# A mixture-of-experts layer on one core: the experts' outputs are written from ScalarE's queue instead of GpSimd's

## The chip, the cores and the metric

One core of one Trainium2 chip runs the program. TensorE (PE) multiplies matrices, VectorE (DVE), ScalarE (ACT) and GpSimd (POOL) do the rest and can issue transfers, and SyncE (SP) issues transfers only. All of them follow their own instruction lists and meet in semaphores. Transfers (DMAs) issued by SyncE and ScalarE belong to the kind that the profile calls hardware_dynamic, those issued by GpSimd to the kind software_dynamic; both kinds run on the core's 16 DMA engines. The metric is the time of one execution on the device, in microseconds.

## What is computed

The program is a two-layer diffusion backbone: 256 context and 512 latent tokens of width 1024 in float32, first an attention layer, then a state-space layer, and behind each a mixture of experts. The part that matters is the latter (`moe_ffn` of the reference, cut):

```python
scores = sigmoid(tok @ w_router)                    # 64 experts, 8 for each token
order = argsort(flat_e)                             # (token, expert) pairs by expert
buf = zeros(...).at[dest].set(tok[stok])            # each expert's tokens in blocks
...
def expert_block(args):
    xb, e = args
    return (silu(xb @ w_gate[e]) * (xb @ w_up[e])) @ w_down[e]
out = lax.map(expert_block, (buf, blk_e))
y = out[dest] * sw[:, None]
routed = segment_sum(y, stok, num_segments=T)
return routed + swiglu(tok, sh_gate, sh_up, sh_down)
```

An expert has 3 MB of weights: w_gate and w_up (1024 x 256) and w_down (256 x 1024), 1 MB each. Layer 0 routes 768 tokens and layer 1 512.

## The kernel before

The (token, expert) pairs, sorted by expert and padded to 64 for each expert's end, are dealt to four runs. A body of the loop takes one piece of 64 rows from each run, as two blocks (u = 0 and 1) of two pieces (h = 0 and 1): a block is 128 rows with two experts' weights. There are four slots for weights in SBUF, slot 2u + h; a slot holds gate, up and down of one expert. When a run's next piece has the same expert as its last, the load is issued but its indices are out of bounds and no weights move. The whole loop is written out for each engine by `body(i, first)`, inside two nested hardware loops, and the order of each engine's instructions is what the code says; the engines wait on semaphores that count blocks.

For block b (slots of u) the work runs so:

- TensorE waits for the weights (`gu_in`), multiplies gate and up at L736 (32 matmuls), picks the next indices (L669), transposes the tokens of block b + 1 and the product h (L233), and multiplies down for block b - 1 at L720 (16 matmuls).
- ScalarE computes the Silu (L1103), copies the transposed tokens (L1105) and copies the first half of block b - 1's output from PSUM to `OS[1 - u]` (L1097). VectorE multiplies h (L1432), makes the gather's and the weights' indices, and copies the second half of the output (L1415).
- GpSimd issues in this order: the gather of tokens for block b + 2 (`gather`, L1764, into `XG[u]`), gate and up of both slots for block b + 2 (`weights`, L1770, semaphore `gu_in`), w_down of both slots of block b + 1 (L1770), and the write of block b - 1's output to memory (`write`, L1800), two DMAs of 64 rows x 1024.

The output of a block in memory is read back by the row gathers after the loop, where each token's eight rows are gathered and mixed by TensorE. For that GpSimd waits, behind the loop, until all writes (`wr0`, `wr1`), gathers and loads have landed. The same semaphores `wr0` and `wr1` tell ScalarE and VectorE that `OS` is free again; each starts with two tiny DMAs into `spare`, which stand in for writes that have not been made.

Of the kernel before, what the change touches and what calls it, by code (L numbers as in the profile page):

```python
# [73 lines left out]
def build(nc, I, O):  # L74
    ctx = ExitStack()
    with ctx:
# [976 lines left out]
        def moe_act(act, A, l):  # L1053
# [38 lines left out]

            def output(u, block, sent):

                act.wait_ge(S(f"dn_mm{l}"), block)
                act.wait_ge(S(f"wr{u}_{l}"), sent)
                act.activation(OS[u][:, 0:512], PS[:, 4, :], ACT.Copy).then_inc(S(f"out_a{l}"), 1)  # L1097

            def body(i, first):
                for u in range(2):  # L1100
                    b = i * 2 + u
                    act.wait_ge(S(f"gu_mm{l}"), b + 1)
                    act.activation(SG[u], PS[:, 2 + u, 0:FE], ACT.Silu).then_inc(S(f"silu{l}"), 1)  # L1103
                    act.wait_ge(S(f"xt_tp{l}"), b + 2)
                    act.activation(XT[1 - u], bank2(0).rearrange("p (j n) -> p j n", j=DC), ACT.Copy).then_inc(S(f"xt_ready{l}"), 1)  # L1105
                    if not (first and u == 0):
                        output(1 - u, b, i * 32 + 32 * u)

            body(0, True)
            with act.Fori(0, -(-most // TURNS)) as q:  # L1110
                with act.If(bodies - q * TURNS > 1):
                    with act.Fori(1, TURNS + 1) as r:
                        i = q * TURNS + r
                        with act.If(bodies - i > 0):
                            body(i, False)
            output(1, act.snap(bodies * 2, min_val=1, max_val=2 * most), act.snap(bodies * 32, min_val=32, max_val=32 * most))
            for n in range(NT):
# [640 lines left out]
        def moe_pool(pool, l):  # L1758
# [21 lines left out]
            for k in range(2):  # L1780
                pool.wait_ge(S(g + f"f_out{k}"), Z(f"f_out{k}") + NT // 2 * 16)
            for u in range(2):
                for h in range(2):
                    pool.dma_start(spare[:, 2 * u + h:2 * u + h + 1], cst[:, 0:1]).then_inc(S(f"wr{u}_{l}"), 16)
            for h in range(2):
# [6 lines left out]
            bodies, most = bodies_of(pool, l)  # L1792

            def write(u, i, outputs):

                pool.wait_ge(S(f"out_a{l}"), outputs)
                pool.wait_ge(S(f"out_v{l}"), outputs)
                for h in range(2):
                    at = pool.snap(bodies * ((2 * u + h) * HB) + i * HB, min_val=0, max_val=(RUNS * most) * HB)
                    pool.dma_start(o_d[l][bass.ds(at, HB), :], OS[u][h * HB:(h + 1) * HB, :]).then_inc(S(f"wr{u}_{l}"), 16)  # L1800

            def body(i, first):
                for u in range(2):
                    b = i * 2 + u

                    pool.wait_ge(S(f"idx_ready{l}"), b + 3)
                    pool.wait_ge(S(f"xt_tp{l}"), b + 1)
                    gather(XG[u], f_d[l], idxg[:, u:u + 1], S(f"xg_in{u}_{l}"))
                    pool.wait_ge(S(f"gu_mm{l}"), b + 1)
                    pool.wait_ge(S(f"widg_ready{l}"), b + 1)  # L1810
                    for h in range(2):
                        weights(("w_gate", "w_up"), 2 * u + h, widg, S(f"gu_in{u}_{l}"))
                    if not (first and u == 0):
                        pool.wait_ge(S(f"dn_mm{l}"), b)
                        pool.wait_ge(S(f"widd_ready{l}"), b)
                        for h in range(2):
                            weights(("w_down",), 2 * (1 - u) + h, widd, S(f"dn_in{1 - u}_{l}"))
                        write(1 - u, i + u - 1, b + 1)

            body(0, True)  # L1820
            with pool.Fori(0, -(-most // TURNS)) as q:
                with pool.If(bodies - q * TURNS > 1):
                    with pool.Fori(1, TURNS + 1) as r:
                        i = q * TURNS + r
                        with pool.If(bodies - i > 0):
                            body(i, False)
            write(1, bodies - 1, pool.snap(bodies * 2 + 1, min_val=1, max_val=2 * most + 1))
            for u in range(2):
# [121 lines left out]
```

## Time and profile before

| | us |
|---|---|
| median of three runs | 3056.65 |
| lowest and highest | 3051.25 and 3070.98 |
| the profiled execution | 3054.02 |
| its span | 3052.3 |
| loop of layer 0, 66 blocks | 798.2 to 1645 |
| loop of layer 1, 48 blocks | 2285.8 to 2946 |

Times in the views are microseconds from the start of the span. A row of the timeline gives the start, the time until the last instruction of the row ended, engine, line, operation, output <- input, the count, and in brackets how long the engine stood idle before and what released it. PE rows merge matmuls; 128x512 f32 x32 is one gate/up group of a block. GB/s is what the DMA engines moved.

### The profile page before, as it was taken

The page shows a single profiled execution, that of the slowest core. Times are in us where ns is not written, and L with a number is a line of the kernel's source. Part 1 is how long each engine was busy: PE and PEld are TensorE (multiplying, and loading weights), DVE is VectorE, ACT ScalarE, POOL GpSimd, SP SyncE. Part 2 cuts the span into 40 slices and gives each one's busy share as a digit, 9 for nine tenths or more (in the row PEclk, how much of TensorE's full clock was granted, in tenths as well). Part 3 has the DMA queues.
Part 4 walks back from the last instruction along what each step waited for, and adds up shares of the span by engine and source line. Part 5 has one row for each costly group of instructions (what it writes and reads, how often), then busy time and mean ns, then how long its engine had stood idle before and what let it go on. Part 6 is the DMA issues. An engine that isn't in the chain of part 4 may idle for free.

```text
span 3052.3 us, 35393 instructions
## 1 busy us (share of the span) xinstructions
PE 2558.4 (84%) x11523; PEld 1160.0 (38%) x11523; DVE 935.1 (31%) x2324; ACT 541.3 (18%) x911; POOL 1293.7 (42%) x1420
## 2 busy tenths in 40 slices
PE   4568989998799999999996967269688989998968
PEld 0134444444333333333332446264343333333323
DVE  4232333325222222222222328920351222222211
ACT  1021222222111111111111145110211111111100
POOL 0000989600266666566666400000014565665553
PEclk9789999999899999999998978689889999999989
DMA  9961962313778988899786945443149999999976
GB/s 339 393 215 60 369 250 91 105 66 147 315 275 299 366 297 308 338 325 354 275 293 228 328 113 172 112 154 98 73 189 371 416 398 342 353 410 401 382 275 224
DMA packets 265184, 802.54 MB, mean 263 GB/s; under 512 B 98190, under 2 KB 111118, under 8 KB 210830
## 3 DMA queue, kind: packets, MB, share of 16 engines
q0 software_dynamic: 145056, 553.88, 48.1%
q1 hardware_dynamic: 120060, 247.78, 23.5%
q8 instruction: 39, 0.64, 0.1%
q14 instruction: 29, 0.24, 0.0%
HBM read 984.40 MB, written 132.61 MB: 366 GB/s over the span
## 4 chain that ended last, share of the span: by engine, by line
PE 62%; DMA 19%; DVE 8%; issue 7%; ACT 1%; POOL 1%; SPq 1%; POOLq 0%; DVEq 0%; ACTq 0%
PE ps L736 20%; DMA sb_ring<-w_up,sb_widg 12%; PE ps L720 9%; PE ps L778 5%; PE ps L233 4%; DMA sb_ring<-ada_w 4%; PE ps L872 4%; PE ps L1024 3%; PE ps L956 2%; PE ps L913 2%; PE ps L994 2%; PE ps L999 2%; PE ps L993 2%; PE ps L685 1%; DVE sb_rows L335 1%
## 5 line engine op out<-in xcount | busy, mean ns | idle before, releaser
L736 PE MATMUL ps<-sb_ring,sb_work 128*64 128x512 f32 x3648 | 851.2, 621 | 104.6 <-DMA sb_ring<-w_up,sb_widg 100.1
L736 PEld LDWEIGHTS ps<-sb_ring,sb_work 128*64 128x64 f32 x3648 | 279.6, 143 | 662.2 <-issue 609.3
L720 PE MATMUL ps<-sb_ring,sb_work 128*64 128x512 f32 x1824 | 416.5, 598 | 2.1 <-DVE sb_work L1415 2.1
L1779 POOL TENSOR_TENSOR sb_work<-sb_work,sb_rows 128x256 f32<-128x256 f32 x10 | 7.7, 766 | 714.7 <-ACT sb_rows L1068 714.7
L1764 POOL DMA_INDIRECT sb_rows<-scratch_f,sb_idxg x118 | 118.3, 1002 | 413.1 <-DVE sb_idxg L1372 402.0
L1770 POOL DMA_INDIRECT sb_ring<-w_gate,sb_widg x228 | 236.2, 1036 | 73.1 <-issue 73.1
L1770 POOL DMA_INDIRECT sb_ring<-w_up,sb_widg x228 | 226.1, 992 | 69.5 <-issue 69.5
L1770 POOL DMA_INDIRECT sb_ring<-w_down,sb_widd x224 | 222.6, 994 | 68.3 <-issue 67.7
L1432 DVE TENSOR_TENSOR sb_work<-sb_work,ps 128x256 f32<-128x256 f32 x114 | 48.0, 421 | 568.6 <-ACT sb_work L1103 568.6
L720 PEld LDWEIGHTS ps<-sb_ring,sb_work 128*64 128x64 f32 x1824 | 120.9, 136 | 212.7 <-issue 199.1
L1380 DVE SCALAR_TENSOR_TENSOR sb_work<-sb_iota_b,sb_work 128x384 bf16<-128x384 bf16 (+1 forms) x236 | 134.3, 569 | 206.4 <-issue 190.2
L1103 ACT ACTIVATE sb_work<-ps 128x256 f32<-128x256 f32 x114 | 43.8, 384 | 866.1 <-PE ps L736 866.1
L1851 POOL TENSOR_TENSOR sb_x<-sb_x 128x512 f32<-128x512 f32 (+1 forms) x48 | 57.5, 1197 | 303.1 <-DMA sb_x<-s_b 299.8
L1415 DVE COPY sb_work<-ps 128x512 f32<-128x512 f32 x114 | 78.8, 692 | 344.0 <-PE ps L720 344.0
L233 PE MATMUL ps<-sb_ident,sb_rows 128*128 128x128 f32 x928 | 133.1, 287 | 10.6 <-DMA sb_rows<-scratch_f,sb_idxg 10.4
L778 PE MATMUL ps<-sb_ring,sb_rows 128*128 128x512 f32 x320 | 140.3, 596 | 0.0
L1105 ACT ACTIVATE sb_work<-ps 128x1024 f32<-128x1024 f32 x114 | 116.8, 1024 | 96.6 <-PE ps L233 96.6
L888 PE MATMUL ps<-sb_ring,sb_csl 128*32 128x512 f32 x384 | 63.0, 788 | 81.9 <-DMA sb_ring<-ada_w 81.9
L233 PE MATMUL ps<-sb_ident,sb_work 128*128 128x128 f32 x376 | 80.1, 323 | 58.9 <-DVE sb_work L1674 53.9
L1800 POOL DMA_DIRECT2D scratch_o<-sb_work x228 | 128.9, 570 | 0.1
L1097 ACT ACTIVATE sb_work<-ps 128x512 f32<-128x512 f32 x114 | 68.1, 597 | 337.0 <-PE ps L720 337.0
L872 PE MATMUL ps<-sb_ring,sb_work 128*128 128x512 f32 x256 | 112.5, 603 | 12.1 <-DMA sb_ring<-w_glu 12.1
(334 smaller groups left out, 3078.2 us busy)
## 6 DMA issues: line engine op xcount, KB each, us to landing
scratch_o<-sb_work POOLq DMA_DIRECT2D x228, 256.0 KB, 8.6
sb_ring<-ada_w SPq DMA_DIRECT2D x24, 2048.0 KB, 14.2
scratch_o<-sb_work SPq DMA_DIRECT2D x34, 1024.0 KB, 4.8
sb_x<-scratch_cc SPq DMA_DIRECT2D x16, 1152.0 KB, 5.2
scratch_w<-sb_x SPq DMA_DIRECT2D x32, 256.0 KB, 2.8
sb_ring<-w_gate SPq DMA_DIRECT2D x8, 1024.0 KB, 11.1
sb_ring<-w_up SPq DMA_DIRECT2D x8, 1024.0 KB, 13.2
sb_ring<-w_down SPq DMA_DIRECT2D x8, 1024.0 KB, 15.4
```

The source lines that it names most:

```text
L233: ins = nc.tensor.transpose(dst[:, j * P:j * P + src.shape[0]], src[:, j::n], ident[0:src.shape[0], 0:src.shape[0]])
L720: mm = nc.tensor.matmul(PS[h * HB:(h + 1) * HB, 4 + half, :], HHT[u][:, j, h * HB:(h + 1) * HB], dn_rhs(2 * u + h, j, half), start=j == 0, ...
L736: mm = nc.tensor.matmul(PS[h * HB:(h + 1) * HB, 2 + u, :], XT[u][:, j, h * HB:(h + 1) * HB], gu_rhs(2 * u + h, j), start=j == 0, stop=j == ...
L778: mm = nc.tensor.matmul(PS[:, 2 * (n % 4) + half, :], DIAG[n % 2][k], GB[n % 2][k][:, half * 512:(half + 1) * 512], start=False, stop=k == ...
L872: mm = nc.tensor.matmul(PS[:, 4 + 2 * (n % 2) + w, :], YT[:, j, m * P:(m + 1) * P], WG[h][:, j, w, :], start=j == 0, stop=j == DC - 1)
L1024: mm = nc.tensor.matmul(PS[:, 2 * (t % 2) + half, :], OT[:, h, t * P:(t + 1) * P], w_o[:, h, half * 512:(half + 1) * 512], start=h == 0, s ...
L1105: act.activation(XT[1 - u], bank2(0).rearrange("p (j n) -> p j n", j=DC), ACT.Copy).then_inc(S(f"xt_ready{l}"), 1)
L1380: ins = v.scalar_tensor_tensor(OH[u][:, N, h * HB:(h + 1) * HB], order, SHIFT[:, 2 * u + h, bass.ds(i, 1)], wanted, ALU.add, ALU.is_equal)
L1415: v.tensor_copy(OS[u][:, 512:1024], PS[:, 5, :]).then_inc(S(f"out_v{l}"), 1)
L1764: pool.indirect_dma_start(out=dst, out_offset=None, in_=table, in_offset=bass.IndirectOffsetOnAxis(ap=index, axis=0)).then_inc(done, 16)
L1770: pool.indirect_dma_start(out=slot(s)[:, m * 2048:(m + 1) * 2048], out_offset=None, in_=I[name].rearrange("l e (p j) n -> (l e p) (j n)", ...
L1800: pool.dma_start(o_d[l][bass.ds(at, HB), :], OS[u][h * HB:(h + 1) * HB, :]).then_inc(S(f"wr{u}_{l}"), 16)
```

## The change

Three things are moved from GpSimd's list to ScalarE's. The tiny DMAs on `wr0` and `wr1` are issued by ScalarE after its first copy of tokens, followed by a wait for the initial filling of memory. The write of a block's output follows ScalarE's own copy of the first half, behind a wait for both halves. And the last write behind the loop is issued by ScalarE too. The bytes, the addresses and the semaphores are the same.

```diff
@@ moe_act @@
+            for u in range(2):
+                for h in range(2):
+                    act.dma_start(spare[:, 2 * u + h:2 * u + h + 1], cst[:, 0:1]).then_inc(S(f"wr{u}_{l}"), 16)
+            act.wait_ge(S("filled"), FILLS)
+
-            def output(u, block, sent):
+            def output(u, block, sent, i, outputs):
                 act.wait_ge(S(f"dn_mm{l}"), block)
                 act.wait_ge(S(f"wr{u}_{l}"), sent)
                 act.activation(OS[u][:, 0:512], PS[:, 4, :], ACT.Copy).then_inc(S(f"out_a{l}"), 1)
+                act.wait_ge(S(f"out_a{l}"), outputs)
+                act.wait_ge(S(f"out_v{l}"), outputs)
+                for h in range(2):
+                    at = act.snap(bodies * ((2 * u + h) * HB) + i * HB, min_val=0, max_val=(RUNS * most) * HB)
+                    act.dma_start(o_d[l][bass.ds(at, HB), :], OS[u][h * HB:(h + 1) * HB, :]).then_inc(S(f"wr{u}_{l}"), 16)
...
-                        output(1 - u, b, i * 32 + 32 * u)
+                        output(1 - u, b, i * 32 + 32 * u, i + u - 1, b + 1)
...
@@ moe_pool @@
-            for u in range(2):
-                for h in range(2):
-                    pool.dma_start(spare[:, 2 * u + h:2 * u + h + 1], cst[:, 0:1]).then_inc(S(f"wr{u}_{l}"), 16)
...
-            def write(u, i, outputs):
-
-                pool.wait_ge(S(f"out_a{l}"), outputs)
-                pool.wait_ge(S(f"out_v{l}"), outputs)
-                for h in range(2):
-                    at = pool.snap(bodies * ((2 * u + h) * HB) + i * HB, min_val=0, max_val=(RUNS * most) * HB)
-                    pool.dma_start(o_d[l][bass.ds(at, HB), :], OS[u][h * HB:(h + 1) * HB, :]).then_inc(S(f"wr{u}_{l}"), 16)
...
                         for h in range(2):
                             weights(("w_down",), 2 * (1 - u) + h, widd, S(f"dn_in{1 - u}_{l}"))
-                        write(1 - u, i + u - 1, b + 1)
...
-            write(1, bodies - 1, pool.snap(bodies * 2 + 1, min_val=1, max_val=2 * most + 1))
```

GpSimd, loop of layer 0, first block of a body, before (the semaphores in brackets are those waited for ahead of the row):

```order
L1764 DMA sb_rows<-scratch_f,sb_idxg 128x1024 [waits xt_tp0]
L1770 DMA sb_ring<-w_gate,sb_widg 128x2048 [waits gu_mm0,widg_ready0]
L1770 DMA sb_ring<-w_up,sb_widg 128x2048
L1770 DMA sb_ring<-w_gate,sb_widg 128x2048
L1770 DMA sb_ring<-w_up,sb_widg 128x2048
L1770 DMA sb_ring<-w_down,sb_widd 128x2048 [waits dn_mm0,widd_ready0]
L1770 DMA sb_ring<-w_down,sb_widd 128x2048
L1800 ISA [waits out_v0,out_a0]
L1800 DMA scratch_o<-sb_work 64x1024
L1800 ISA
L1800 DMA scratch_o<-sb_work 64x1024
```

and of the change:

```order
L1775 DMA sb_rows<-scratch_f,sb_idxg 128x1024 [waits xt_tp0]
L1781 DMA sb_ring<-w_gate,sb_widg 128x2048 [waits gu_mm0,widg_ready0]
L1781 DMA sb_ring<-w_up,sb_widg 128x2048
L1781 DMA sb_ring<-w_gate,sb_widg 128x2048
L1781 DMA sb_ring<-w_up,sb_widg 128x2048
L1781 DMA sb_ring<-w_down,sb_widd 128x2048 [waits dn_mm0,widd_ready0]
L1781 DMA sb_ring<-w_down,sb_widd 128x2048
```

The two writes behind w_down are gone, and the next row of GpSimd's list is the next block's gather. ScalarE, the same place of the loop, before:

```order
L1103 ACTIVATE sb_work<-ps 128x256 [waits gu_mm0]
L1104 REGISTER_ALU
L1105 ACTIVATE sb_work<-ps 128x1024 [waits xt_tp0]
L1096 REGISTER_ALU [waits dn_mm0]
L1097 ACTIVATE sb_work<-ps 128x512 [waits wr1_0]
```

and of the change:

```order
L1113 ACTIVATE sb_work<-ps 128x256 [waits gu_mm0]
L1114 REGISTER_ALU
L1115 ACTIVATE sb_work<-ps 128x1024 [waits xt_tp0]
L1101 REGISTER_ALU [waits dn_mm0]
L1102 ACTIVATE sb_work<-ps 128x512 [waits wr1_0]
L1107 ISA [waits out_v0,out_a0]
L1107 DMA scratch_o<-sb_work 64x1024
L1107 ISA
L1107 DMA scratch_o<-sb_work 64x1024
```

The two writes now stand directly behind the copy that completes ScalarE's half, ahead of the next block's Silu (L1113).

## Rows read from the trace of the kernel before

**Rows 1.** Page, busy time by engine.

```profile
PE 2558.4 (84%) x11523; PEld 1160.0 (38%) x11523; DVE 935.1 (31%) x2324; ACT 541.3 (18%) x911; POOL 1293.7 (42%) x1420
```

**Rows 2.** Page, the chain that ended last, by engine and line.

```profile
PE 62%; DMA 19%; DVE 8%; issue 7%; ACT 1%; POOL 1%; SPq 1%; POOLq 0%; DVEq 0%; ACTq 0%
PE ps L736 20%; DMA sb_ring<-w_up,sb_widg 12%; PE ps L720 9%; PE ps L778 5%; PE ps L233 4%; DMA sb_ring<-ada_w 4%; PE ps L872 4%; PE ps L1024 3%; PE ps L956 2%; PE ps L913 2%; PE ps L994 2%; PE ps L999 2%; PE ps L993 2%; PE ps L685 1%; DVE sb_rows L335 1%
```

**Rows 3.** Stretches: length, busy by engine, PEclk, DMA share, GB/s.

```profile
798.20:1645.00 846.80, 804.69 (x4176) 317.46 (x4176) 207.70 (x583) 129.80 (x194) 530.08 (x579) 0.97 0.86 315
2285.80:2946.00 660.20, 598.27 (x2935) 233.59 (x2935) 138.35 (x424) 93.70 (x141) 377.21 (x418) 0.95 0.97 382
```

**Rows 4.** Waits: in total us, times, longest.

```profile
POOL sb_rows L1764 <- DVE sb_idxg L1372: 402.0, 111, 23.2
...
PE ps L736 <- DMA sb_ring<-w_up,sb_widg: 100.1, 37, 9.6
```

**Rows 5.** Timeline of PE, ScalarE, VectorE and GpSimd, 869 to 906.

```profile
869.77 7.04 PE L736 MATMUL ps<-sb_ring,sb_work 128*64 128x512 f32 x32
...
881.73 7.04 PE L736 MATMUL ps<-sb_ring,sb_work 128*64 128x512 f32 x32
...
897.00 8.78 PE L736 MATMUL ps<-sb_ring,sb_work 128*64 128x512 f32 x32 [3.15 <-DMA sb_ring<-w_up,sb_widg]
...
882.02 0.60 ACT L1097 ACTIVATE sb_work<-ps 128x512 f32<-128x512 f32 x1 [2.92 <-PE ps L720]
888.81 0.38 ACT L1103 ACTIVATE sb_work<-ps 128x256 f32<-128x256 f32 x1 [6.19 <-PE ps L736]
...
882.03 0.69 DVE L1415 COPY sb_work<-ps 128x512 f32<-128x512 f32 x1 [3.00 <-PE ps L720]
...
879.94 1.00 POOL L1764 DMA_INDIRECT sb_rows<-scratch_f,sb_idxg  x1 [2.02 <-DVE sb_idxg L1372]
...
885.49 0.99 POOL L1770 DMA_INDIRECT sb_ring<-w_up,sb_widg  x1 [0.30 <-issue]
...
889.06 1.13 POOL L1800 DMA_DIRECT2D scratch_o<-sb_work  x2
```

**Rows 6.** Stretches as in rows 3.

```profile
884.00:886.00 2.00, 2.00 (x12) 0.59 (x10) 1.03 (x3) 0.00 (x0) 1.70 (x2) 1.00 0.82 270
886.00:893.00 7.00, 7.00 (x44) 3.16 (x42) 1.07 (x4) 1.41 (x2) 4.58 (x6) 1.00 1.00 404
...
2762.00:2779.00 17.00, 12.21 (x62) 4.63 (x62) 3.48 (x11) 2.42 (x4) 11.30 (x14) 1.00 1.01 421
807.00:831.00 24.00, 12.30 (x64) 5.13 (x64) 3.58 (x12) 2.55 (x4) 13.19 (x14) 0.90 1.02 412
```

**Rows 7.** Timeline of PE, three other gate/up groups behind a wait.

```profile
1220.44 9.72 PE L736 MATMUL ps<-sb_ring,sb_work 128*64 128x512 f32 x32 [4.05 <-DMA sb_ring<-w_up,sb_widg]
...
2455.53 7.09 PE L736 MATMUL ps<-sb_ring,sb_work 128*64 128x512 f32 x32 [2.45 <-DMA sb_ring<-w_up,sb_widg]
...
2925.19 8.78 PE L736 MATMUL ps<-sb_ring,sb_work 128*64 128x512 f32 x32 [3.24 <-DMA sb_ring<-w_up,sb_widg]
```

**Rows 8.** End of layer 0's loop: two rows of timeline, one of chain.

```profile
1655.04 0.69 DVE L1415 COPY sb_work<-ps 128x512 f32<-128x512 f32 x1 [3.95 <-PE ps L720]
...
1657.01 2.19 POOL L1800 DMA_DIRECT2D scratch_o<-sb_work  x4
...
1658.67 4.52 DMA scratch_o<-sb_work
```

**Rows 9.** Timeline, start of layer 0's loop.

```profile
787.35 2.38 POOL L1784 DMA_DIRECT2D sb_spare<-sb_cst  x4
...
795.79 1.15 PE L233 MATMUL ps<-sb_ident,sb_rows 128*128 128x128 f32 x8 [1.96 <-DMA sb_rows<-scratch_f,sb_idxg]
```

**Rows 10.** DMA issues (KB each, us to landing); SyncE's issues (ns min/median/max).

```profile
scratch_o<-sb_work POOLq DMA_DIRECT2D x228, 256.0 KB, 8.6
...
scratch_so<-sb_work SPq DMA_DIRECT2D x10, 512.0 KB, 3.0
...
L412 SPq DMA_DIRECT2D scratch_so<-sb_work x10: 319/320/332, 735.0 to 2277.0; - x10
```

More of the change, by code:

```diff
@@ L1115, in moe_act @@
                             body(i, False)
-            output(1, act.snap(bodies * 2, min_val=1, max_val=2 * most), act.snap(bodies * 32, min_val=32, max_val=32 * most))
+            output(1, act.snap(bodies * 2, min_val=1, max_val=2 * most), act.snap(bodies * 32, min_val=32, max_val=32 * most),
+                   bodies - 1, act.snap(bodies * 2 + 1, min_val=1, max_val=2 * most + 1))
             for n in range(NT):
```

## The prediction

> **What bounds the kernel now.** I read the whole before the part. The profiled execution took 3054.02 us around a span of 3052.3 us, so 1.7 us lie outside the span; the median of the three runs is 3056.65 us, 2.6 us above the profiled one. The first view is the busy time by engine: PE is busy 84% of the span, GpSimd (POOL) 42%, ScalarE 18% [rows 1]. The second is the chain that ended last: 62% of it is PE and 19% is DMA, and the only DMA there with a large share is the expert weights' last load of a slot, w_up, with 12% of the span [rows 2]. GpSimd and its queue hold 1%. So the instruction that is moved is issued by an engine that is not on the path. What can move the time is where its bytes stand among the weights' bytes.
>
> The third view is the two expert loops as stretches [rows 3]. The loop of layer 0 lasts 846.8 us for 66 blocks of 128 slots at 315 GB/s, that of layer 1 660.2 us for 48 blocks at 382 GB/s. An undisturbed block takes 11.96 us from one gate/up group to the next (869.77 to 881.73) [rows 5]: seven microseconds of gate/up matmuls, then the pick, the transposes and the down product. 65 such periods are 777 us and 47 are 562 us, so the loops lose 70 and 98 us. The list of waits names it: PE waits 37 times for w_up, 100.1 us in all, 9.6 us at most [rows 4]. The other two thirds of a microsecond for each microsecond waited (168 minus 100 is 68 us) are mostly PE's slower clock after a wait: 32 matmuls take 7.04 us at the full clock, 8.78 us behind a wait of 3.15 us, 9.72 us behind one of 4.05 us, and 7.09 us, so no loss, behind one of 2.45 us [rows 5, 7]. The clock has two levels here, 2.4 and 1.2 GHz.
>
> GpSimd, by contrast, waits in the loops too: before 111 of the 118 row gathers it had nothing to do until VectorE's indices came, 402.0 us in all [rows 4].
>
> **One double load, step by step.** A block whose two slots both get a new expert is where PE waits. In the example [rows 5] the gate/up matmuls of one block end at 876.8. GpSimd issues the gather of tokens at 879.94, then gate and up for two slots, the last at 885.49; then w_down; then at 889.06 the write of the block's output, though the two halves of that output are ready at 882.6 and 882.7 (ScalarE 882.02 + 0.60, VectorE 882.03 + 0.69). PE then waits 3.15 us and starts at 897.00, when up has landed. From 884 to 886 the DMA engines move 270 GB/s, from 886 to 893 404 GB/s [rows 6]; in a stretch with a full queue they reach 421 GB/s, and with SyncE's and GpSimd's queues both loaded, 412 GB/s [rows 6]. So two queues together don't move more than one. The output, written after the weights on the same queue, goes out behind the bytes for which PE waits; this is the sense of its present place.
>
> **The change, part by part.**
>
> *Off GpSimd.* 228 write issues [rows 10], two for each block, 1.13 us together [rows 5], leave it: 129 us in all. After the write it waits anyway, 2.02 us in the example before the next gather [rows 5], and so in 111 of 118 cases [rows 4]. The gather comes no earlier, since VectorE's index sets it. Gain: 0. For the few gathers that do come from a late GpSimd, at most 5 x 1.3 us = 6.5 us is to be had, if a wait of PE follows; I take 0.
>
> *Onto ScalarE.* After its half of the copy ScalarE now also waits for VectorE's half, which ends 0.1 us later, computes two addresses and issues two DMAs. SyncE needs about 0.32 us for such an issue [rows 10] (no row shows ScalarE's; bounds 0.1 us, and 0.6 us as GpSimd's nearly is). Queued behind it is the Silu of the next block, at 888.81, before which ScalarE now stands idle for 6.19 us [rows 5]. 0.1 + 2 x 0.6 us and some register work, 2 us at the very most, is covered by that: 0. Without this cover it would be 2 us x 114, on PE's path through the h product.
>
> *The bytes come earlier.* This is the term that decides. The write of 2 x 256 KB [rows 10], 0.524 MB, is issued at about 883.3 instead of 889.06, and on a queue of its own, so it isn't behind the loads. It then travels in the same microseconds as gate and up. At 421 GB/s [rows 6] it takes 0.524 / 0.421 = 1.25 us of all 16 engines, and up lands that much later, unless the engines had a gap: at 884 to 886 they move 270 instead of 421 GB/s, which leaves room for up to 0.3 MB. In the example the price is therefore between 0.5 and 1.25 us. On the other side, in a stretch where the queue never empties, the total is the same and only the order changes: such a stretch is pushed back once, not at each wait. Of the 37 waits 25 lie past the loops' first blocks and last over 2.3 us (the first at 897.00, the last at 2925.19 [rows 5, 7]). For them I take 0.8 us as a mean, nearer to the 1.25 us of the saturated rows than to nothing: 25 x 0.8 = **+20 us**. Bounds: 0, and 25 x 1.25 = 31 us.
>
> *Clock.* The present waits cost 68 us beside their own 100. A longer wait costs more clock in one case and nothing in another [rows 5, 7], so I take 0.5 us for each us added, not 0.68: **+10 us**, bounds 0 and 21.
>
> The Trainium skill speaks against this change as well. Its page "DMA: Bandwidth & Descriptors", section "Queues, rings and completion order", says that each DMA engine takes the queues with work in turn, packet by packet; its "Rules for kernel authors" say that spreading DMAs over the issuing engines brings no bandwidth, only issue time. The two-queue row above, 412 beside 421 GB/s, agrees. By that rule the whole write gets ahead of the last weights, which by the rows' figures is the bound of 31 us; were the queues served one after the other, it would be nothing.
>
> *The end of each loop.* The last output is complete at 1655.73. GpSimd is then still issuing the skipped weights, begins four write issues at 1657.01 and ends them at 1659.2; the write lands at 1663.19 (1658.67 and 4.52 us in the chain) [rows 8], and only then may the gathers of the mixed rows begin. With the change ScalarE issues both by about 1656.9, a write lands in about 3.0 us (SyncE's writes of 512 KB; GpSimd's took 8.6 us in a full queue [rows 10]), so 1659.8 instead of 1663.2: **-3.4 us**, and the same in layer 1, **-6.8 us** together. Bounds 0 and -9 (both start ends). All of it is on the path, since PE has nothing to do but wait for these rows.
>
> *The start of layer 0.* GpSimd's four tiny DMAs into spare, 2.38 us, stand ahead of the first gather, for which PE waits 1.96 us [rows 9]. Once the gather comes earlier, ScalarE's last copy for the shared expert, for which PE also waits, is late next: I take **-0.8 us**, bounds 0 and -1.96. On ScalarE the four follow the copy of the first tokens and lie beside the first gate/up group, 7 us: 0. Its new wait for the zero-filled memory was met already at its own earlier wait of the same kind.
>
> Sum: +20 + 10 - 6.8 - 0.8 = +22 us; 3054 + 22 = 3076 us, against the median of the runs 3079 us.
>
> **Rivals.**
> (a) *It costs much more.* Blocks with one new expert have loads that land just in time, and the late write turns them into waits. Besides the 25 there may be 20 such blocks; 45 x 1.25 us with the present clock share of 0.68 gives 45 x 1.25 x 1.68 = 94 us, less 7.6: 3140 us. It decides from the point where these blocks' margin is under 1.25 us. For it: small waits do occur in the list (37, not 25). Against: layer 0 runs at 315 GB/s on average, well under 421 [rows 3, 6].
> (b) *The write falls into the gap.* The engines are not full at 884 to 886 [rows 6], nor between the gather and the first gate. If the write fits there, only the two ends and the start remain: 3054 - 7.6 = 3046 us. Against: it is issued when the first gate already flows.
> (c) *Faster.* In a full queue the write of the block before stands ahead of the next gather and gates. If the separate queue's packets fill times in which an engine waits between packets of the first, each wait in the busy loop of layer 1 shrinks by its 1.25 us: of the 37 waits some 30, with the clock, 30 x 1.25 x 1.68 = 63 us, less 7.6: 2984 us at best, half of it 3015. Against: two loaded queues gave 412 GB/s, not more than one [rows 6].
> (d) *It does nothing*, since the DMAs are issued at the old time after all. Excluded by the order of the instructions: ScalarE has nothing between its copy and the issue but the wait for VectorE.
>
> **How the numbers follow.** Forecast (3060 to 3095): 0.50. (a), 3095 to 3140: 0.20. (b), 3040 to 3060: 0.20. (c), under 3026: 0.10. 1% of 3056.65 is 30.6 us, about what a measurement of this kernel can tell from no change: faster is under 3026, slower over 3087. Slower is (a) and a quarter of the forecast, 0.33; faster 0.10; within 1% 0.57. The range leaves out (c) and the upper half of (a): 3035 to 3120 us.
>
> **What would show it.** In the new profile: GpSimd without the 129 us of write issues, its idle time before the gathers grown by about the same; ScalarE's Silu still waiting for PE alone; the write's time from issue to landing down from 8.6 to 3 to 5 us; PE's wait for w_up up from 100 to about 120 us, the double loads' waits at about 4 instead of 3.2 us and more 32-matmul groups over 8 us; the gap between GpSimd's last issue and the first gather of rows at the loop's end 3.4 us shorter. The forecast is wrong if the waits for w_up don't grow (then (b) or (c)), or if many new short waits appear in blocks that had none (then (a)).

## The result: 1.5% slower

| | before | after |
|---|---|---|
| median, us (4 runs each) | 3057.74 | 3100.93 |
| lowest and highest | 3051.25 and 3070.98 | 3093.85 and 3106.14 |
| the profiled execution | 3054.02 | 3093.85 |
| its span | 3052.3 | 3092.0 |
| first to last gate/up group, layer 0 | 839.9 | 856.0 |
| the same, layer 1 | 653.1 | 681.2 |

The ratio after to before is 1.0146, with a 95% interval of 1.0124 to 1.0168. The change costs 43 us by the medians and 39.8 us by the profiled executions. "The loops" below are the last two rows together, from the start of the first gate/up group to the start of the last: 1493.0 us before and 1537.2 us after.

Busy time by engine, to be held against [rows 1]:

```profile
PE 2567.1 (83%) x11523; PEld 1164.6 (38%) x11523; DVE 930.9 (30%) x2324; ACT 541.3 (18%) x911; POOL 1146.4 (37%) x1184
```

GpSimd has 147 us less work and 236 instructions fewer. PE is busy 9 us longer with the same number of matmuls. The two loops as stretches (columns as in [rows 3]):

```profile
797.90:1660.90 863.00, 808.71 (x4177) 319.98 (x4178) 204.83 (x583) 129.81 (x194) 447.80 (x453) 0.97 0.85 309
2299.00:2987.30 688.30, 606.12 (x2935) 236.53 (x2935) 136.43 (x424) 93.70 (x141) 322.71 (x327) 0.94 0.94 367
```

Both are longer, and the same bytes move at 309 and 367 GB/s where they moved at 315 and 382. The list of waits (total us, times, longest), beside [rows 4]:

```profile
POOL sb_rows L1775 <- DVE sb_idxg L1383: 592.9, 113, 24.7
...
PE ps L736 <- DMA sb_ring<-w_up,sb_widg: 132.5, 43, 6.7
```

GpSimd stands idle 191 us longer before its gathers. PE waits 32.4 us longer for w_up. Taken apart group by group, the 25 waits that the prediction counted rose from 83.4 to 113.7 us (+30.3, or 1.21 us each); the short waits, under 2.3 us before, rose from 7.1 us in 11 cases to 12.9 us in 17 (+5.8); and the one long wait in the third block of layer 0 fell from 9.6 to 6.0 us (-3.7).

The block of [rows 5], in the timeline of all engines after:

```profile
877.32 0.95 POOL L1775 DMA_INDIRECT sb_rows<-scratch_f,sb_idxg  x1 [3.25 <-DVE sb_idxg L1383]
...
879.87 0.99 POOL L1781 DMA_INDIRECT sb_ring<-w_up,sb_widg  x1 [0.30 <-issue]
880.37 1.43 ACTq L1107 DMA_DIRECT2D scratch_o<-sb_work  x2
...
882.46 1.02 POOL L1781 DMA_INDIRECT sb_ring<-w_up,sb_widg  x1 [0.30 <-issue]
...
886.22 0.38 ACT L1113 ACTIVATE sb_work<-ps 128x256 f32<-128x256 f32 x1 [6.19 <-PE ps L736]
...
896.61 9.46 PE L736 MATMUL ps<-sb_ring,sb_work 128*64 128x512 f32 x32 [5.35 <-DMA sb_ring<-w_up,sb_widg]
```

The gather starts 3.10 us after the end of the gate/up group before it (877.32 after 874.22), as it did before (3.13 us: 879.94 after 876.81). The write is issued at 880.37, ahead of the second slot's loads, and ScalarE's Silu still waits 6.19 us for PE, so the issue is hidden. But up lands 2.2 us later against PE's work: PE waits 5.35 instead of 3.15 us, and its matmuls take 9.46 instead of 8.78 us. One of the groups of [rows 7], the one at 2455.53 that had lost nothing to the clock, now stands so:

```profile
2478.42 8.74 PE L736 MATMUL ps<-sb_ring,sb_work 128*64 128x512 f32 x32 [5.33 <-DMA sb_ring<-w_up,sb_widg]
```

Its wait grew by 2.88 us (from 2.45) and its 32 matmuls by 1.65 us (from 7.09). Over all 114 groups the busy time of gate and up grew by 10.0 us at the same number of matmuls, which is the price of the slower clock there. The row of the page, before and after:

```profile
L736 PE MATMUL ps<-sb_ring,sb_work 128*64 128x512 f32 x3648 | 851.2, 621 | 104.6 <-DMA sb_ring<-w_up,sb_widg 100.1
L736 PE MATMUL ps<-sb_ring,sb_work 128*64 128x512 f32 x3648 | 861.2, 627 | 138.8 <-DMA sb_ring<-w_up,sb_widg 132.5
```

What the DMA engines did around the write: two stretches (columns as in [rows 3]), then the queues with their packets, MB and share of the 16 engines in 881 to 885,

```profile
883.00:885.50 2.50, 2.50 (x14) 0.86 (x12) 0.00 (x0) 0.00 (x0) 1.89 (x3) 1.00 0.90 229
885.50:890.00 4.50, 4.50 (x32) 2.30 (x30) 1.07 (x4) 1.41 (x2) 1.29 (x2) 1.00 1.01 403
```

```profile
q0 software_dynamic: 124, 0.91, 81.5%
```

and in 885 to 890.5:

```profile
q0 software_dynamic: 219, 1.60, 73.7%
q10 hardware_dynamic: 157, 0.52, 23.3%
```

ScalarE's queue, q10, moves nothing in the thin stretch at 229 GB/s, although the write was issued at 880.37. All of its 0.52 MB goes out after 885, beside the loads, at an engine share of 1.01. The write did not use the thin stretch. Nor was there much to use: the engines moved only 229 GB/s, but they were busy for 0.90 of that time.

The 5 us between issue and packets are no constant. The write of the block before was issued at 868.50 while few loads were on their way, and from 869.6 to 872 the queues show all of it:

```profile
q10 hardware_dynamic: 160, 0.52, 82.3%
```

Counted over the packets of all 114 pairs of writes, the first packet follows the first issue after 1.1 us at least, 3.8 us in the median and 5.2 us at most.

The end of layer 0's loop, beside [rows 8]. First VectorE's first work on the mixed rows before, then the rows after:

```profile
1663.38 3.31 DVE L1458 TENSOR_SCALAR sb_rows<-sb_ident,sb_work 128x128 f32<-128x128 f32 x16 [7.65 <-POOLq L1835]
```

```profile
1670.87 0.69 DVE L1426 COPY sb_work<-ps 128x512 f32<-128x512 f32 x1 [3.95 <-PE ps L720]
1671.77 0.99 POOL L1781 DMA_INDIRECT sb_ring<-w_down,sb_widd  x1 [0.30 <-issue]
1671.88 1.19 ACTq L1107 DMA_DIRECT2D scratch_o<-sb_work  x2
...
1676.31 3.23 DVE L1469 TENSOR_SCALAR sb_rows<-sb_ident,sb_work 128x128 f32<-128x128 f32 x16 [4.74 <-POOLq L1833]
```

VectorE's idle time between the last copy and the first work on mixed rows was 7.65 us before and is 4.74 us, so this part gained 2.9 us. From one layer's last gate/up group to what follows, the program is 2.6 us shorter behind layer 0 and 1.6 us behind layer 1; up to layer 0's first group it is 0.2 us shorter. The account of the profiled executions: waits for w_up +32.4, slower clock in gate and up +10.0, the rest of the loops +1.8, ends -4.2, start -0.2; together +39.8 us. The 3 us between this and the difference of the medians are variation from one execution to the next.

### The profile page after: what moved, and what is told of

It is laid out like the page before. It is cut to its first block and busy times, and to the rows that moved or that the text cites. A ratio compares the mean times of both kernels' runs of the same rounds, so it can differ in the third digit from the quotient of the medians.

```text
span 3092.0 us, 35395 instructions
## 1 busy us (share of the span) xinstructions
PE 2567.1 (83%) x11523; PEld 1164.6 (38%) x11523; DVE 930.9 (30%) x2324; ACT 541.3 (18%) x911; POOL 1146.4 (37%) x1184
## 3 DMA queue, kind: packets, MB, share of 16 engines
q0 software_dynamic: 126560, 494.10, 42.5%
q1 hardware_dynamic: 120060, 247.78, 23.1%
q10 hardware_dynamic: 19392, 59.79, 5.6%
## 5 line engine op out<-in xcount | busy, mean ns | idle before, releaser
L1781 POOL DMA_INDIRECT sb_ring<-w_gate,sb_widg x228 | 225.7, 990 | 73.9 <-issue 73.9
L1113 ACT ACTIVATE sb_work<-ps 128x256 f32<-128x256 f32 x114 | 43.8, 384 | 910.5 <-PE ps L736 910.5
L872 PE MATMUL ps<-sb_ring,sb_work 128*128 128x512 f32 x256 | 111.6, 599 | 12.3 <-DMA sb_ring<-w_glu 12.3
L233 PEld LDWEIGHTS ps<-sb_ident,sb_rows 128*128 128x128 f32 x928 | 113.3, 194 | 8.8 <-DMA sb_rows<-scratch_f,sb_idxg 5.6
## 6 DMA issues: line engine op xcount, KB each, us to landing
sb_ring<-w_up SPq DMA_DIRECT2D x8, 1024.0 KB, 12.9
```

What stands on the lines that cost most here:

```text
L233: ins = nc.tensor.transpose(dst[:, j * P:j * P + src.shape[0]], src[:, j::n], ident[0:src.shape[0], 0:src.shape[0]])
L872: mm = nc.tensor.matmul(PS[:, 4 + 2 * (n % 2) + w, :], YT[:, j, m * P:(m + 1) * P], WG[h][:, j, w, :], start=j == 0, stop=j == DC - 1)
L1781: pool.indirect_dma_start(out=slot(s)[:, m * 2048:(m + 1) * 2048], out_offset=None, in_=I[name].rearrange("l e (p j) n -> (l e p) (j n)", ...
```

## The experiments

Three theories stood at the outset. A: the write's bytes travel ahead of the weights for which PE waits, so what counts is their place among these bytes. B: a separate queue costs by itself. C: the issue and the wait on ScalarE cost. All ratios are against the kernel before, measured again beside each run on the same chip; its median there was 3060 to 3064 us, so the expected times of the later runs are best read as ratios.

The loops come from one profiled execution of each version. How far they vary can be seen from two pairs that have the same loops but for the last write: their sums differ by 2.5 us (the kernel before and the one with only the last write from ScalarE) and by 1.2 us (the two with the weights ahead of the gather), but a single loop by up to 6.8 us.

### The writes without their bytes, from either engine

The change with writes of 64 B for each row instead of 4096 B; memory is filled with zeros beforehand for all blocks, which adds 42 MB to the attention stage (289.72 MB on SyncE's queue against 247.78) and makes the whole time no measure of the loops. The loops are the measure.

```diff
-  act.dma_start(o_d[l][bass.ds(at, HB), :], OS[u][h * HB:(h + 1) * HB, :])
+  act.dma_start(o_d[l][bass.ds(at, HB), 0:16], OS[u][h * HB:(h + 1) * HB, 0:16])
```

> The changed kernel (ScalarE writes), but each of its 228 writes carries 64 bytes of a row instead of 4096, and the memory that the rows are later read from is filled beforehand, in the attention stage; the experts' outputs thus don't reach the result. It is compared with the twin below, in which GpSimd issues the same thin writes. Theory A (the bytes travel among the gate and up loads for which PE waits): without bytes nothing is left to collide, this kernel is 4 to 8 us faster than its twin, the gain at the two ends of the loops. Theory B (a second queue is dearer whenever packets stand in it): most of the 43 us between change and before goes too, since few bytes stand in it, but 5 to 15 us slower than the twin remain. Theory C (the issue and the wait on ScalarE cost): all of the 43 us remain, this kernel is 40 us slower than its twin.

Measured: 3092.07 us, ratio 1.0112 (1.0065 to 1.0159), loop of layer 0 820.3 us; 48 blocks of layer 1 636.9 us.

```profile
PE ps L736 <- DMA sb_ring<-w_up,sb_widg: 84.0, 26, 6.3
```

The same edit in the kernel before, where GpSimd issues the write:

```diff
-  pool.dma_start(o_d[l][bass.ds(at, HB), :], OS[u][h * HB:(h + 1) * HB, :])
+  pool.dma_start(o_d[l][bass.ds(at, HB), 0:16], OS[u][h * HB:(h + 1) * HB, 0:16])
```

> The kernel before with the same thin writes and the same filling; the twin of the thin ScalarE kernel, it leaves out the same. The filling adds some 70 MB of writes to the attention stage in both, so the time against before says little: it may be 0 to 100 us longer there. In the loops, theory A: PE's waits for w_up fall from 100 us to 80 to 95 us, since here the write stood behind the loads and only delayed the next ones. Theories B and C: 100 us, as before.

Measured: 3101.34 us, 1.0132 (1.0089 to 1.0175), loop of layer 0 825.7 us; 48 blocks of layer 1 642.4 us.

```profile
PE ps L736 <- DMA sb_ring<-w_up,sb_widg: 95.2, 29, 8.1
```

Layer 1 can't be held against the kernels with whole writes. What layer 0 writes is read by layer 1's router, so with outputs missing the tokens go to other experts there: both thin kernels have 116 gate/up groups instead of 114 (50 blocks in layer 1), and PE waits for w_up at other blocks, which is in the 84.0 and 95.2 us. The row of the page of the first thin kernel:

```profile
L736 PE MATMUL ps<-sb_ring,sb_work 128*64 128x512 f32 x3712 | 854.5, 615 | 90.0 <-DMA sb_ring<-w_up,sb_widg 84.0
```

Layer 0 has the same 66 blocks in all of them:

| loop of layer 0, us | 64 B a row | 4096 B a row | the bytes cost |
|---|---|---|---|
| GpSimd issues, behind w_down | 825.7 | 839.9 | 14 |
| ScalarE issues | 820.3 | 856.0 | 36 |

So in layer 0 the bytes cost 22 us more on ScalarE's queue, and without the bytes ScalarE's version is not slower. C falls, and so does B as a cost that does not hang on the bytes. Between the thin twins the medians differ by 9.3 us, of which the ends take some 4; their profiled executions are the fastest of one and the slowest of the other, and the 5.4 us by which their loops of layer 0 differ are no more than two equal loops can. Whether taking the issue off GpSimd gains a few us of its own is open.

### Half the bytes

The thin kernel of ScalarE with 2048 B for each row, so half of each output is left out; the filling is the same.

```diff
-  act.dma_start(o_d[l][bass.ds(at, HB), 0:16], OS[u][h * HB:(h + 1) * HB, 0:16])
+  act.dma_start(o_d[l][bass.ds(at, HB), 0:512], OS[u][h * HB:(h + 1) * HB, 0:512])
```

> The thin ScalarE kernel (filling included), but each write carries half a row, 2048 of 4096 bytes, so half the outputs are left out. Theory A: the loops' length goes with the bytes, half way from 1457 us (64 bytes) to 1537 us (all): 1485 to 1510 us; the whole time near 3092 + 40 = 3130 us, since the filling is in it. Theory B as a cost for each DMA and not for each byte: within 15 us of 1457 or of 1537 us.

Measured: 3117.47 us, 1.0182 (1.0149 to 1.0215), loop of layer 0 832.3 us. (Layer 1 has 50 blocks here too.)

```profile
PE ps L736 <- DMA sb_ring<-w_up,sb_widg: 98.8, 27, 7.7
```

In layer 0 the first half of the bytes costs 12 us and the second 24; half way would have been 838.2 us. (The expectation adds both loops and so mixes in layer 1.) So the cost seems not to be in proportion, as if some spare transfer time took part of the first half. But 6 us below the half way is within what one loop varies, and one profiled execution of each stands behind this.

### The same bytes earlier in GpSimd's own queue

If A holds, no second queue is needed to lose time. The kernel before, with the write between the gate/up loads of the first and of the second slot:

```diff
 for h in range(2):
     weights(("w_gate", "w_up"), 2 * u + h, widg, S(f"gu_in{u}_{l}"))
+    if h == 0 and not (first and u == 0):
+        write(1 - u, i + u - 1, b + 1)
...
-    write(1 - u, i + u - 1, b + 1)
```

> The kernel before, all on GpSimd's one queue, but the write is issued between the gate/up loads of the block's first and second slot, 3 to 5 us earlier than before, so it stands ahead of the last up in the same queue. Theory A: as slow as the change or somewhat less, since the first slot's loads stay ahead of it: 3080 to 3105 us, PE's waits for w_up 115 to 135 us. Theories B and C: no second queue and nothing on ScalarE, 3050 to 3062 us, waits 100 us.

Measured: 3121.19 us, 1.0193 (1.0149 to 1.0238), loops 877.5 + 686.6 = 1564.1 us.

```profile
PE ps L736 <- DMA sb_ring<-w_up,sb_widg: 150.7, 56, 5.9
```

This is the change's place in the line without its queue, and it costs even more than the change, and more than expected: 56 blocks wait instead of 37. GpSimd's own issuing of the write now also stands ahead of the second slot's loads; in the median the last w_up is issued 9.7 us after the end of a gate/up group instead of 8.4. How much of the loss is this delay and how much the bytes, this run doesn't tell. The second position is behind both slots' gate and up, ahead of w_down:

```diff
     weights(("w_gate", "w_up"), 2 * u + h, widg, S(f"gu_in{u}_{l}"))
+write(1 - u, i + u - 1, b + 1)
...
-write(1 - u, i + u - 1, b + 1)
```

> The kernel before, but GpSimd's write stands behind both slots' gate/up loads and ahead of w_down: earlier by 2.6 us than before, yet behind every byte that PE waits for next. Theory A: no more than the kernel before, 3052 to 3066 us, waits for w_up 95 to 108 us. If the mere fact that the write is issued earlier counted, it would lie half way to the kernel with the early write, 3070 to 3085 us. Theories B and C: 3050 to 3062 us.

Measured: 3070.07 us, 1.0026 (1.0002 to 1.0050), loops 836.4 + 670.4 = 1506.8 us.

```profile
PE ps L736 <- DMA sb_ring<-w_up,sb_widg: 109.9, 40, 8.5
```

The write that belongs to the example is issued 9.3 us after the end of a gate/up group (893.31 after 884.04), half way between the change (6.2 us) and before (12.3 us); yet it costs a sixth of what the change costs. The time itself lies 4 us above A's range, at the lower edge of the rival's; but the kernel before ran at 3063.5 us beside it, and half way to the early write would have been a ratio of 1.010. So the time of issue alone is not what decides; being behind the last awaited load is.

### ScalarE's own queue, but later

Now the change with a later issue. First one block later, behind ScalarE's copy of the next tokens, 13.5 us after the end of a gate/up group instead of 6.2 (the expectation counted 14.3):

```diff
 act.activation(..., ACT.Copy)            # the transposed tokens
+if not first:
+    write(u, i - 1, b)                   # the two DMAs of the block before
...
-output(1 - u, b, i * 32 + 32 * u, i + u - 1, b + 1)
+output(1 - u, b, i * 32 + 32 * u)
```

> The changed kernel, ScalarE's own queue and all, but ScalarE issues a block's write one block later, behind its copy of the next block's tokens: some 2.3 us after a gate/up group ends, ahead of GpSimd's next gate loads, at nearly the place in time at which GpSimd's write stood before (0.3 us after that end). Theory A (the bytes travel among the gate and up loads): the two loops together last 1490 to 1505 us as before (1493; the change 1537), and the time is 3050 to 3068 us. Theory B (the second queue is dearer) and theory C (ScalarE's issue): 3090 to 3105 us, loops 1530 us or more.

Measured: 3074.02 us, 1.0056 (1.0031 to 1.0081), loops 832.4 + 673.9 = 1506.3 us. The 25 waits have a mean of 4.02 us, against 3.34 before and 4.55 in the change.

```profile
PE ps L736 <- DMA sb_ring<-w_up,sb_widg: 109.4, 29, 6.7
```

Most of the loss is gone, but not all: 3074.02 us lies above A's 3050 to 3068 and well below the 3090 to 3105 of B and C. The next run therefore has the same edit right behind the Silu, 12.2 us after the end of a gate/up group, which is when GpSimd issued the write before (12.25 us: 889.06 against 876.81).

> The changed kernel's queue at the old time: ScalarE issues a block's write right behind the next block's Silu, 0.4 us after a gate/up group ends, the moment at which GpSimd issued it before. What is left of the change is then the queue alone. The write 2 us later cost 13 us over the kernel before. Theory A (only the time of the bytes counts): 3050 to 3066 us, loops 1485 to 1503 us together (before 1493). Theory B (the separate queue shares the engines instead of standing in line, or its packets are dearer): it stays at 3070 to 3080 us, loops about 1506 us.

Measured: 3088.45 us, 1.0092 (1.0069 to 1.0115), loops 844.9 + 686.8 = 1531.7 us; mean of the 25 waits 4.68 us.

```profile
PE ps L736 <- DMA sb_ring<-w_up,sb_widg: 126.4, 29, 6.2
```

In its timeline the write and the wait that follows:

```profile
887.07 1.20 ACTq L1110 DMA_DIRECT2D scratch_o<-sb_work  x2
...
896.69 9.67 PE L736 MATMUL ps<-sb_ring,sb_work 128*64 128x512 f32 x32 [4.79 <-DMA sb_ring<-w_up,sb_widg]
```

its queues in 889 to 893:

```profile
q0 software_dynamic: 161, 1.19, 82.8%
q10 hardware_dynamic: 54, 0.22, 13.4%
```

and in 891 to 896:

```profile
q0 software_dynamic: 519, 1.45, 74.8%
q10 hardware_dynamic: 160, 0.52, 25.8%
```

The write of the kernel before, issued at 889.06 and 889.63 at the same place, by its time to landing:

```profile
DMA to landing us min/median/max: 7.9/8.3/8.7
```

By the expectation as it stood this is a miss for A, which had 3050 to 3066 us, and comes nearer to B in the form "shares the engines instead of standing in line", which had 3070 to 3080. At the old time of issue the write still costs 0.9%: on a queue of its own all its 0.52 MB passes between 891 and 896, before up has landed at 896.69. In the kernel before, issued at the same moment behind the loads in one queue, it landed at 896.99 and 898.35, when PE had its weights. So A as "the write goes out too early" is wrong; what holds is "the write is no longer behind the awaited loads", whatever the time. Why an issue 1.3 us later costs so much less (1.0056 against 1.0092) isn't shown.

### Only the last write from ScalarE

The kernel before, with the last write of each loop issued by ScalarE on a semaphore of its own:

```diff
 output(1, ...)
+for h in range(2):
+    act.dma_start(o_d[l][...], OS[1][h * HB:(h + 1) * HB, :]).then_inc(S(f"last{l}"), 16)
@@ moe_pool @@
-write(1, bodies - 1, ...)
```

> The kernel before, only the very last write behind each loop is issued by ScalarE, with a semaphore of its own. By the prediction's term this gives 3.4 us for each layer, 6.8 us together; the profile of the change showed 7.65 us from the last copy to the first scaled identity shrink to 4.75 us, so 2.9 us each, 5.8 us together: 3050 to 3056 us against 3060, ratio 0.998.

Measured: 3057.33 us, 0.9987 (0.9967 to 1.0007).

```profile
1649.66 1.31 ACTq L1122 DMA_DIRECT2D scratch_o<-sb_work  x2
...
1655.69 3.31 DVE L1464 TENSOR_SCALAR sb_rows<-sb_ident,sb_work 128x128 f32<-128x128 f32 x16 [6.36 <-POOLq L1842]
```

VectorE's idle time falls from 7.65 to 6.36 us only. The output of the block before the last is still written by GpSimd here, behind w_down:

```profile
1650.62 1.15 POOL L1806 DMA_DIRECT2D scratch_o<-sb_work  x2
```

and the row gathers wait for that one as well. So this run takes away less than the change does. A gain of a tenth of a per cent can't be told from none here.

### The first slot's weights ahead of the gather

If the place among the bytes is what counts, the weights themselves should gain by it. GpSimd waits 402 us for the gather's index [rows 4] while nothing hinders the first slot's loads. The kernel before, with this order:

```diff
+pool.wait_ge(S(f"gu_mm{l}"), b + 1)
+pool.wait_ge(S(f"widg_ready{l}"), b + 1)
+weights(("w_gate", "w_up"), 2 * u, widg, S(f"gu_in{u}_{l}"))
 gather(...)
-pool.wait_ge(S(f"gu_mm{l}"), b + 1)
-pool.wait_ge(S(f"widg_ready{l}"), b + 1)
-for h in range(2):
-    weights(("w_gate", "w_up"), 2 * u + h, widg, S(f"gu_in{u}_{l}"))
+weights(("w_gate", "w_up"), 2 * u + 1, widg, S(f"gu_in{u}_{l}"))
```

> The kernel before, all on GpSimd, but gate and up of the first slot are issued as soon as the slot is free, ahead of the gather of tokens, which waits another 2 to 3 us for its indices; the second slot follows the gather. If PE's waits come from the time at which the last up's bytes get their turn (theory A), loads that begin some 4 us earlier end earlier by up to that much where the queue is not full: PE's waits for w_up fall from 100 us to 30 to 60 us, and with the clock that they cost the time falls by 60 to 110 us, 2950 to 3000 us. If they came from the engines' rate alone, nothing changes: 3050 to 3065 us. Against a gain: the gather may now be late, with waits of PE for the tokens.

Measured: 3034.61 us, 0.9911 (0.9888 to 0.9934), loops 812.7 + 655.2 = 1467.9 us.

```profile
PE ps L233 <- DMA sb_rows<-scratch_f,sb_idxg: 92.5, 38, 7.4
...
PE ps L736 <- DMA sb_ring<-w_up,sb_widg: 4.2, 8, 1.4
```

A gain, but a smaller one than expected: the waits for w_up are all but gone, and 92.5 us of waits for the gathered tokens have come in their place. With the change put on top:

> The changed kernel (writes on ScalarE's queue) with the same earlier gate and up. Theory A: the change costs only where loads are awaited; the earlier loads leave margin, so the cost of the change over its GpSimd twin falls from 43 us to 10 to 30 us in the waits and gains 6 us at the ends: 2960 to 3010 us. Theories B and C: the full 43 us again over the twin.

Measured: 3055.79 us, 0.9983 (0.9965 to 1.0001), loops 836.0 + 652.5 = 1488.5 us.

```profile
PE ps L233 <- DMA sb_rows<-scratch_f,sb_idxg: 97.4, 48, 7.4
```

Against its twin the change costs 21 us here, half as much as in the kernel before; its loops are 20.6 us longer, inside A's 10 to 30, while the time itself lies above the expected 2960 to 3010, as the twin's had. That it is less because the loads have more margin is argued, not shown. With the last write alone from ScalarE:

> The earlier gate loads together with the last write of each loop on ScalarE. The parts measured 0.9911 and 0.9987 alone and don't touch each other: 0.9898, 3030 us. If the end of the loop has nothing to gain, 0.9911.

Measured: 3026.62 us, 0.9897 (0.9878 to 0.9916), loops 814.0 + 655.1 us. The expectation held, but the step from 0.9911 is within the intervals.

Since the tokens had become late, the last order puts only w_gate of the first slot ahead of the gather, and its w_up behind:

```diff
-weights(("w_gate", "w_up"), 2 * u, widg, S(f"gu_in{u}_{l}"))
+weights(("w_gate",), 2 * u, widg, S(f"gu_in{u}_{l}"))
 gather(...)
+weights(("w_up",), 2 * u, widg, S(f"gu_in{u}_{l}"))
```

> The kernel with the earlier gate loads (3035 us), but only w_gate of the first slot goes ahead of the gather of tokens, w_up behind it, so 1 MB instead of 2 MB stands before the tokens. There PE's waits for w_up had fallen to 9 us and waits for tokens had come up at 92 us. Theory A: 2.5 us less before the tokens, 2.5 us more before the last up only where the gather is issued late: waits for tokens 40 to 60 us, for w_up 10 to 30 us, 3005 to 3030 us. If the gather's own issue time, not the bytes ahead, sets the tokens' landing, nothing changes: 3030 to 3040 us.

Measured: 2995.13 us, 0.9787 (0.9766 to 0.9808), loops 800.6 + 629.9 = 1430.5 us. It is the fastest version of all, 2.1% under the kernel before, and beyond what I expected. Its waits:

```profile
POOL sb_ring L1770 <- PE ps L736: 220.5, 105, 20.6
...
POOL sb_rows L1764 <- DVE sb_idxg L1372: 145.5, 108, 5.4
...
PE ps L736 <- DMA sb_ring<-w_up,sb_widg: 44.6, 27, 3.4
...
PE ps L233 <- DMA sb_rows<-scratch_f,sb_idxg: 31.2, 27, 4.5
```

PE's two waits together are 75.8 us, against 100.1 us for w_up alone before. GpSimd idles 366 us instead of 402: 145.5 us ahead of the gather, and now 220.5 us ahead of w_gate, until PE is done with the slot. What has changed is what it does in between: the first w_gate is issued 1.0 us after the end of a gate/up group (882.53 after 881.57) instead of 4.4 us (881.25 after 876.81).

## Why the prediction came out as it did

The sign was right, and so was the mechanism in the main: the write's bytes travel among the awaited loads and PE waits longer for w_up. The time lay inside the range, but the move was 43 us where 22 was forecast, and the term that decides was mis-sized. By its steps:

**Off GpSimd: 0.** Its idle time took up the freed time as said, and more (+191 us, since PE itself waits longer). The gathers start 3.1 us after the gate/up group as before. The thin twins leave room for a gain of some 5 us from the issue's move, within the bound of 6.5 us, and don't tell it from 0.

**Onto ScalarE: 0.** Right. An issue takes 0.48 us, inside the bounds of 0.1 and 0.6:

```profile
L1107 ACTq DMA_DIRECT2D scratch_o<-sb_work x228: 480/481/1547, 824.3 to 2998.9; - x114
```

The Silu waits for PE alone, 6.19 us as before.

**The bytes come earlier: 25 x 0.8 = +20 us. This is the term that failed.** It was mis-sized: the 25 waits grew by 1.21 us each, +30.3 us, next to the bound of 31 us that the saturated rows gave (1.25 us). I had taken less for two reasons, and neither held. The thin stretch at 884 to 886 was read by its 270 GB/s as room for 0.3 MB; its engine share was 0.82 [rows 6], which leaves 0.36 us or 0.15 MB, and after the change it is 0.90. And the write doesn't meet that stretch: its packets begin 5 us after the issue, when the engines already run at 403 GB/s. The issue's time was held against the gap, not the packets' time. Short waits, put at nothing by the forecast, brought another 5.8 us: rival (a)'s mechanism in a small measure, six new waits instead of twenty. Less the 3.7 us of the first long wait the term measured +32.4 us.

That the mean came out so close to 1.25 us is in part luck. One by one the 25 waits changed by -0.7 to +2.9 us; three of them, late in layer 1, did not grow, and in the example the growth was 2.20 us. Of the step's two reasons, "earlier" and "a queue of its own", the second alone was enough for most of the loss, as the run at the old time of issue shows (1.0092 of 1.0146).

The Trainium skill's rule from "DMA: Bandwidth & Descriptors", section "Queues, rings and completion order", that each engine takes queues with work in turn, agrees with the rows: in 885 to 890.5 the two queues share the engines, and the whole write passes beside 1.60 MB of loads. The prediction said that the sum by that rule was the upper bound, and on the mean of the 25 waits this was the better number.

**Clock: +10 us.** Measured +10.0 us in gate and up, and 11.8 us with the rest of the loops. But the term belonged to 20 us of waits, and this came with 32: 0.36 us for each us added, not 0.5. The rate was too high and the waits too few, so that the term came out is luck.

**The ends: -6.8 us.** Measured -4.2 us. The write's landing was taken from SyncE's 3.0 us; over the whole run it is 6.1 us:

```profile
scratch_o<-sb_work ACTq DMA_DIRECT2D x228, 256.0 KB, 6.1
```

The median is that of full loops, so at the quiet end of a loop it says little. What the end shows is 2.9 us less idle time before VectorE's first scaled identity in layer 0, against 3.4.

**The start: -0.8 us.** Measured -0.2 us, inside the bounds.

**Rivals.** (a) has a part in the result, above. (b), the gap, is refuted by the queue rows: the write passes at an engine share of 1.01. The half-size run hints that there is some room, but not for the whole write. (c), faster, did not come. (d) is excluded by the write's issue at 880.37.

Shown by experiment: that the loss in layer 0 hangs on the bytes and not on the issue (the thin twins), that on one queue the same write costs much more ahead of the second slot's loads than behind them (1.0193 against 1.0026), and that an issue at the old time doesn't cure it on a queue of its own. Argued only: how much of the 1.0193 is GpSimd's later issuing; why a given block's up is late by 2.2 or 2.9 us while the write alone takes 1.25 us; and why ScalarE's packets start between 1.1 and 5.2 us after the issue.

## What to carry to other kernels

A position behind the loads that are waited for, in the same queue, is a priority: moving a write from there to a queue of its own lets it share the engines with these loads, even if it is issued no earlier. Before freeing an issuing engine, look whether it waits anyway; here it idled 402 us in the loops, and the useful thing was to let it issue the first slot's gate load in that time (0.9787). When there is a gap into which a transfer might fit, read it by the engines' busy share and not by GB/s, and price it from the start of the transfer's packets, not from its issue. And when a trial leaves data out, check that what follows still does the same work: here the thin kernels' second loop had two blocks more.

## What the runs showed of the hardware

- ScalarE needs 481 ns for the issue of a DMA of 64 rows x 4 KB. The first packets of its queue follow after 1.1 us when few loads are on their way (issue at 868.50), and after 5.2 us in the example (issue at 880.37, no packet in 881 to 885). The bytes of the write don't set this: with 64 B a row the median is 3.7 us, with 4096 B 3.8 us.
- The engines can be busy and yet move few bytes: 0.90 busy at 229 GB/s from 883 to 885.5, 1.01 at 403 GB/s right after it.
- In the change the same bytes took more engine time. q10 has 59.79 MB in 5.6% of 3092.0 us, 173 us of the 16 engines. GpSimd's queue fell from 48.1% of 3052.3 us to 42.5% of 3092.0 us, 154 us less for the same bytes:

```profile
q0 software_dynamic: 126560, 494.10, 42.5%
...
q10 hardware_dynamic: 19392, 59.79, 5.6%
```

This isn't shown to be the price of a second queue. With the write moved up in GpSimd's own queue and nothing on ScalarE's, all 553.88 MB took 47.7% of 3127.7 us, which is 24 us more than before:

```profile
q0 software_dynamic: 145056, 553.88, 47.7%
```

- With a second queue the two together moved 385 GB/s at the place of the example (2.12 MB in 885 to 890.5), no more than the loads alone, which had 404 GB/s [rows 6].
